# Grouping the small tiled matmuls of an mLSTM step: four sample updates and four sample numerators in front of the z projection

### What is the reference?

```python
num = einsum('bhts,bhsv->bhtv', s, v) + w_inter[..., None] * einsum('bhtd,bhdv->bhtv', q, C)
h = num / maximum(abs(den), exp(-m_t))[..., None]
kw = k * w_state[..., None]
C_new = decay[..., None, None] * C + einsum('bhsd,bhsv->bhdv', kw, v)
# then per-head norm of h, sigmoid(o) * h * silu(z), branch projections, merge, w_out, residual, RMSNorm
```

### Which lines change?

The four 32-row updates of a chunk are issued together, into NUM, a PJ bank (a new use, "su", in the rotation between o and z), CU0 and CU1. The four 32-column numerators follow at once, and z after them. The order of a chunk's end was: o, updates 0 and 1, scores, y transpose, z, updates 2 and 3, numerator, sample numerators, first half of the prompt update. It becomes: o, scores, y transpose, four updates, sample numerators, z, numerator, first half of the prompt update. VectorE's four state updates now all stand behind its mask. As "su" takes a place in the rotation of two PJ banks, z uses the bank that o used.

```diff
@@ -434,6 +435,7 @@
             if c == 15:
                 pj(("k", h, 16), "A", ("k", h))
             pj(("o", h, c), "A", ("o", h))
+            pj(("su", h, c), "D")
             pj(("z", h, c), "A", ("z", h))
     tp(("y", NH - 1, 16))
     tp(("y", NH - 1, 0))
@@ -497,11 +499,12 @@
     def cu_pos(h, c, dc):
         if dc >= 2:
-            return 132 * h + 2 + 8 * c + dc - 2
-        return 132 * h + dc if c == 0 else 132 * h + 8 * c + dc
-
-    def cus_pos(h, c, dc):
-        return 132 * h + 8 * c - 4 + dc
+            return N_CU * h + 2 + 7 * c + dc - 2
+        return N_CU * h + dc if c == 0 else N_CU * h + 7 * c + dc
+
+    def cus_pos(h, c, r):
+
+        return N_CU * h + 7 * c - 3 + (0, None, 1, 2)[r]
     def CH(h, c):
@@ -616,27 +619,36 @@
                 ins = e.matmul(out=ST[:, 256 + 8 * t:264 + 8 * t], lhsT=G3[0:36, c0:c1], rhs=cfs("sel"), start=True, stop=True)
             ins.then_inc(pe_wcol, 1)
-        def cu_bank(n):
-            if n >= 2:
-                e.wait_ge(dve_cu, n - 1)
-            return CU[n % 2]
+        def cu_bank(h, c, dc):
+
+            if dc >= 2:
+                e.wait_ge(dve_cu, cu_pos(h, c, dc - 2) + 1)
+            elif c > 0:
+                e.wait_ge(dve_cu, cus_pos(h, c, dc + 2) + 1)
+            elif h > 0:
+                e.wait_ge(dve_cu, cu_pos(h - 1, 16, dc + 2) + 1)
+            return CU[dc % 2]
         def chunk_update(h, c, dc0):
             for dc in range(dc0, dc0 + 2):
-                b = cu_bank(cu_pos(h, c, dc))
+                b = cu_bank(h, c, dc)
                 if c == 0:
                     e.matmul(out=b[:, :], lhsT=kwE[:, dc * 128:(dc + 1) * 128], rhs=vmeta[:, :], start=True, stop=True).then_inc(pe_cu, 1)
                 else:
                     e.matmul(out=b[:, :], lhsT=kw[c % 2][:, dc * 128:(dc + 1) * 128], rhs=vt[c % 2][:, :], start=True, stop=True).then_inc(pe_cu, 1)
-        def sample_update(h, c, r0):
+        def sample_update(h, c):
             e.wait_ge(act_vm, 4 * h + step_i(c) + 1)
+            if CH(h, c) > 1:
+                e.wait_ge(dve_yln, CH(h, c) - 1)
+            b1 = bank(("su", h, c))
+            e.wait_ge(dve_cu, cu_pos(h, c - 1, 3) + 1)
             d0 = 128 * step_dc(c)
-            for r in range(r0, r0 + 2):
-                b = cu_bank(cus_pos(h, c, r))
-                e.matmul(out=b[:, :], lhsT=kwE[32 * r:32 * r + 32, d0:d0 + 128], rhs=vm[step_i(c) % 2][32 * r:32 * r + 32, :], start=True, stop=True,
-                         tile_position=(32 * r, 0)).then_inc(pe_cu, 1)
+            for r in range(4):
+                ins = e.matmul(out=(NUM, b1, CU[0], CU[1])[r][:, :], lhsT=kwE[32 * r:32 * r + 32, d0:d0 + 128], rhs=vm[step_i(c) % 2][32 * r:32 * r + 32, :],
+                               start=True, stop=True, tile_position=(32 * r, 0))
+                ins.then_inc(pe_pj if r == 1 else pe_cu, 1)
         def y_transpose(h, c):
             tp_bank(("y", h, c))
@@ -686,8 +698,7 @@
             for dc in range(4):
                 ins = e.matmul(out=ST[:, 136:137], lhsT=q[:, dc, t0:t0 + 128], rhs=nbP[:, 4 * h + dc:4 * h + dc + 1], start=False, stop=(dc == 3))
             ins.then_inc(pe_nd, 1)
-            if CH(h, c) > 1:
-                e.wait_ge(dve_yln, CH(h, c) - 1)
+            e.wait_ge(dve_cu, cus_pos(h, c, 0) + 1)
             e.matmul(out=NUM[:, :], lhsT=SWT[:, :], rhs=vt[c % 2][:, :], start=True, stop=False)
             for dc in range(4):
                 e.wait_ge(act_cb, 4 * CH(h, c) - 3 + dc)
@@ -754,14 +765,13 @@
             if c == 15:
                 tokens("k", h, 16)
             tokens("o", h, c)
-            sample_update(h, c, 0)
             scores(h, c)
             if c > 1:
                 y_transpose(h, c - 1)
+            sample_update(h, c)
+            sample_num(h, c)
             tokens("z", h, c)
-            sample_update(h, c, 2)
             mlstm(h, c)
-            sample_num(h, c)
             chunk_update(h, c, 0)
         def pool_tile(j, t):
@@ -1271,20 +1282,23 @@
                     e.wait_ge(act_cb, 4 * CH(h, c) - 3 + dc)
                 e.wait_ge(pe_cu, n + 1)
                 if c == 0:
-                    e.tensor_copy(out=cst[:, dc, :], in_=CU[n % 2][:, :]).then_inc(dve_cu, 1)
+                    e.tensor_copy(out=cst[:, dc, :], in_=CU[dc % 2][:, :]).then_inc(dve_cu, 1)
                 else:
-                    e.scalar_tensor_tensor(out=cst[:, dc, :], in0=cst[:, dc, :], scalar=decb[:, 4 * c + h:4 * c + h + 1], in1=CU[n % 2][:, :],
+                    e.scalar_tensor_tensor(out=cst[:, dc, :], in0=cst[:, dc, :], scalar=decb[:, 4 * c + h:4 * c + h + 1], in1=CU[dc % 2][:, :],
                                            op0=ALU.mult, op1=ALU.add).then_inc(dve_cu, 1)
-        def sample_state(h, c, r0):
+        def sample_state(h, c):
             cst = Css[(CH(h, c) - 1) % NSC]
+            key = ("su", h, c)
             e.wait_ge(pool_cs, CH(h, c))
-            for r in range(r0, r0 + 2):
-                n = cus_pos(h, c, r)
-                e.wait_ge(pe_cu, n + 1)
+            for r in range(4):
+                if r == 1:
+                    e.wait_ge(pe_pj, pj_done(key))
+                else:
+                    e.wait_ge(pe_cu, cus_pos(h, c, r) + 1)
                 dcol = 4 * (17 + 4 * r + step_i(c)) + h
-                e.scalar_tensor_tensor(out=cst[:, r, :], in0=cst[:, r, :], scalar=decb[:, dcol:dcol + 1], in1=CU[n % 2][:, :],
-                                       op0=ALU.mult, op1=ALU.add).then_inc(dve_cu, 1)
+                e.scalar_tensor_tensor(out=cst[:, r, :], in0=cst[:, r, :], scalar=decb[:, dcol:dcol + 1], in1=(NUM, bank_of(key), CU[0], CU[1])[r][:, :],
+                                       op0=ALU.mult, op1=ALU.add).then_inc(dve_pj if r == 1 else dve_cu, 1)
         def y_norm(h, c):
             e.wait_ge(act_GR, CH(h, c))
@@ -1351,10 +1365,9 @@
             if c > 1:
                 y_norm(h, c - 1)
             chunk_state(h, c - 1, 2)
-            sample_state(h, c, 0)
             e.wait_ge(pe_S, CE(h, c))
             e.tensor_tensor(out=SWT[:, :], in0=ST[:, 0:128], in1=cfs("maskP"), op=ALU.mult).then_inc(dve_mask, 1)
-            sample_state(h, c, 2)
+            sample_state(h, c)
             e.wait_ge(pe_nd, CE(h, c))
             n4 = slice(4 * h, 4 * h + 4)
             e.wait_ge(dve_nb, CE(h, c - 1))
```

More of the change, by code:

```diff
@@ L24 @@
 N_SET = 5
+N_CU = 116
 def place_of(s, t):
@@ L907, in tensor_program @@
         e.wait_ge(act_pj, pj_free[P3_FIRST - 1][1])
-        e.wait_ge(dve_cu, 132 * NH)
+        e.wait_ge(dve_cu, N_CU * NH)
+        e.wait_ge(dve_pj, pj_read(("su", NH - 1, 16)))
         e.wait_ge(dve_ylnE, NH)
```

### What does the profiler show before the change?

The page is one execution under the profiler, slowest core; times in us unless marked ns, Lnnn a source line. Parts: engine busy times, 40 slices in busy tenths (PEclk is TensorE's granted clock), DMA queues, the critical chain, the costliest instruction groups (busy, mean ns, idle before and its releaser), DMA issues.

```text
span 1507.2 us, 27993 instructions; the slowest of 8 cores (1495.3 to 1507.2 us)
## 1 busy us (share of the span) xinstructions
PE 1407.2 (93%) x8392; PEld 654.0 (43%) x8392; DVE 740.8 (49%) x1472; ACT 665.6 (44%) x1283; POOL 411.3 (27%) x390
## 2 busy tenths in 40 slices
PE   4688699999999999999999999999987999799996
PEld 2344354444444444444444444444433445344452
DVE  2342522567665556665655773756751222124425
ACT  3445313556565555664656555566540111112112
POOL 3111001334343444443443533543440000000001
PEclk9899889999999999999999999999988999899998
DMA  9696015355766589666686874875787236725406
GB/s 181 147 200 111 17 70 105 112 182 176 181 204 184 150 227 240 184 189 179 176 202 192 234 183 146 220 212 177 226 210 165 85 91 149 176 84 199 157 25 204
DMA packets 135995, 246.90 MB, mean 164 GB/s; under 512 B 9099, under 2 KB 48907, under 8 KB 135834
## 3 DMA queue, kind: packets, MB, share of 16 engines
q1 hardware_dynamic: 95758, 205.70, 42.6%
q0 software_dynamic: 40096, 39.41, 18.2%
HBM read 191.11 MB, written 94.11 MB: 189 GB/s over the span
## 4 chain that ended last, share of the span: by engine, by line
PE 84%; DMA 6%; DVE 4%; issue 3%; ACT 2%; SPq 1%; POOL 1%; DVEq 0%; ACTq 0%; POOLq 0%
PE PJ L570 30%; PE PJ L586 7%; PE CU L630 4%; PE NUM L694 3%; PE CU L638 3%; PE CU L877 3%; PE PJ L877 3%; PE PJ L850 2%; PE NUM L850 2%; PE CU L850 2%; PE SN L877 2%; PE CU L802 1%; PE ST L675 1%; PE SN L714 1%; PE CU L570 1%
## 5 line engine op out<-in xcount | busy, mean ns | idle before, releaser
L570 PE MATMUL PJ<-ring,hnT 128*128 128x512 bf16 x2256 | 522.4, 379 | 2.6 <-ACT GE L961 2.6
L570 PEld LDWEIGHTS PJ<-ring,hnT 128*128 128x128 bf16 x2256 | 216.6, 98 | 250.0 <-issue 7.7
L1286 DVE SCALAR_TENSOR_TENSOR Css<-Css,decb,CU 128x512 f32<-128x512 f32 x256 | 180.0, 745 | 124.1 <-PE CU L638 124.1
L1276 DVE SCALAR_TENSOR_TENSOR Cst<-Cst,decb,CU 128x512 f32<-128x512 f32 x256 | 179.9, 744 | 114.0 <-PE CU L630 112.2
L1532 POOL TENSOR_SCALAR to<-to 128x512 f32<-128x512 f32 x64 | 95.4, 1491 | 303.6 <-ACT to L961 303.6
L1035 ACT ACTIVATE Cbf<-Cst,decb 128x512 bf16<-128x512 f32 x256 | 170.3, 714 | 7.8 <-DVE Cst L1274 5.4
L1077 ACT ACTIVATE GR<-zs,sm 128x512 f32<-128x512 f32 x64 | 46.2, 722 | 233.4 <-POOL sm L1539 233.4
L1515 POOL CAST Csb<-Css 128x2048 bf16<-128x2048 f32 x64 | 120.8, 1887 | 3.0 <-DMA Css<-sC 3.0
L586 PE MATMUL PJ<-hnT,ring 128*128 128x512 bf16 x512 | 113.8, 379 | 0.2 <-ACT qT L961 0.2
L1535 POOL TENSOR_TENSOR zs<-to,zs 128x512 f32<-128x512 f32 x64 | 81.4, 1272 | 43.1 <-ACT zs L961 43.1
L1506 POOL TENSOR_SCALAR rs<-ss 128x1 f32<-128x1 f32 (+1 forms) x34 | 6.6, 194 | 289.9 <-ACT sqy L1152 204.9
(11 more groups left out here) (298 smaller groups left out, 2062.9 us busy)
## 6 DMA issues: line engine op xcount, KB each, us to landing
Css<-sC SPq DMA_DIRECT2D x64, 1024.0 KB, 9.1
C_s<-Css SPq DMA_DIRECT2D x64, 1024.0 KB, 5.8
ring<-w_in POOLq DMA_DIRECT2D x28, 1024.0 KB, 14.0
yTs<-ysp SPq DMA_DIRECT2D x32, 512.0 KB, 6.1
xt<-xp SPq DMA_DIRECT2D x16, 512.0 KB, 7.8
ysp<-yTb SPq DMA_DIRECT2D x16, 512.0 KB, 4.0
ypS<-ypsp SPq DMA_DIRECT2D x32, 256.0 KB, 4.0
xr<-xp SPq DMA_DIRECT2D x16, 512.0 KB, 5.4
```

The lines of the kernel that those rows point to most:

```text
L570: ins = e.matmul(out=b[:, :], lhsT=hnT[:, kc, c0:c1], rhs=w[:, kc, :], start=(kc == 0), stop=(kc == 7))
L1276: e.scalar_tensor_tensor(out=cst[:, dc, :], in0=cst[:, dc, :], scalar=decb[:, 4 * c + h:4 * c + h + 1], in1=CU[n % 2][:, :], op0=ALU.mult, ...
L1286: e.scalar_tensor_tensor(out=cst[:, r, :], in0=cst[:, r, :], scalar=decb[:, dcol:dcol + 1], in1=CU[n % 2][:, :], op0=ALU.mult, op1=ALU.add ...
```

### What were the times without the change?

| | before |
| --- | --- |
| time, median of 3 runs | 1509.44 us (1508.78 to 1514.28) |
| profiled execution, time | 1508.76 us |
| its span, slowest core | 1507.2 us |
| cores, shortest to longest span | 1495.3 to 1507.2 us |
| TensorE matmul busy | 1407.2 us (93%) |
| VectorE / ScalarE / GpSimd busy | 49% / 44% / 27% |
| granted TensorE clock, slowest core | 0.973 |
| the chain that ended last | PE 84%, DMA 6%, DVE 4%, issue 3%, ACT 2% |
| 32-row sample updates, L638 | x256, 51.0 us busy |
| 32-column sample numerators, L714 | x256, 25.6 us busy |
| TensorE's waits for others, 270 to 1115 us | 3.3 us in all |

### What was expected?

TensorE was taken to bound the kernel between about 270 and 1115 us. Packing saves 33 us, z's wait gives back 5, so 28 us in sum: 1481 us, range 1471 to 1494.

### Did it help?

New time over old: 1.0144, so slower.

The changed kernel takes 1532.57 us (median of 4 runs, 1531.81 to 1533.84), the kernel before 1510.26 us beside it. The ratio is 1.0144, with a 95% interval of 1.0122 to 1.0166. Runs in which the cores of a die showed a lower granted clock, and took longer for it, are left out of all times and ratios here. The profiled execution of after took 1531.87 us, its slowest core 1530.3 us, at a granted clock of 0.973, as before.

The account below looks back on a forecast made before the run.

Parts of the forecast that it names:

- The packing saves TensorE 0.52 us a chunk: TensorE's updates and numerators at a chunk's end: grouped together they cost 0.74 us instead of 1.26, 33 us in 64 chunks.
- slot: TensorE's time for one tiled pair: 0.42 us, one stream of 0.22 and about 0.10 for each change of tile shape.
- the new group of updates and numerators: TensorE's four updates and four sample numerators standing together: two streams and three changes of tile shape, 0.74 us.
- The change of shape behind the transposes: One of the three tile-shape changes around TensorE's updates and numerators, each taken as about 0.10 us.
- All four updates ahead of z bring the statistics up to 0.5 us forward: Numerator's statistics: no longer behind the second pair's updates, they start up to 0.5 us sooner, with most of ScalarE's chain.
- z waits 0.1 us for the read of o in 48 chunks, 5 us: z in o's old PJ bank: it waits for ScalarE's read of o, 0.1 us in chunks without a q block.
- The strongest way to the other side: VectorE's four updates do not advance the statistics; o's read, z and numerator loop in about 11.1 us, 1511 us; no separate chance.

### Why was the prediction wrong?

The forecast was 1481 us (1471 to 1494) with a chance of 0.90 for faster; measured were 1532.57 us, 1.0144 times the time before. It foresaw that the regrouped matmuls spare TensorE work and that z would wait a little for o's read, and it let the numerator's statistics come sooner; the last is what failed. The main cause: freed from the second pair's updates, VectorE reaches a one-column multiply-and-maximum just when GpSimd multiplies the gates of o and z, and is held until that product ends, 1.28 us at the median instead of 0.21. The numerator's statistics stand behind it, and the order of the reads and z's new bank make the rest of the chunk wait for them. With that one operation written with a single tensor input and nothing else changed, the kernel took 1496.7 us.

- **The packing saves TensorE 0.52 us a chunk: right in kind, somewhat too large.** The four 32-row updates in four banks do run side by side (starts within 0.01 us, 0.37 to 0.39 us each), and one slot and one change of tile shape went. In the kernel in which TensorE hardly waits (nothing held ahead of the statistics, o read ahead of the casts) the commonest chunk is 10.61 us, against 11.04 before: 0.43 us, or 27.5 us in 64 chunks, not 33. The mis-sized term is the new group of updates and numerators: it cost 0.80 us in that chunk where the forecast had 0.74, and more in others. The change of shape behind the transposes costs about 0.14 us there, not 0.10. In before the first matmul behind such a change starts about 0.1 us later than in an unbroken row (756.15 where 756.05 was due). TensorEngine Tiling (Array Packing) in the Trainium skill (Key Properties) says that changing the tile mode drains the engine; these late starts agree with it.
- **All four updates ahead of z bring the statistics up to 0.5 us forward: this is the step that failed.** The statistics start 0.74 us behind the numerator's end, where before they started 0.61 us behind it. VectorE was indeed done with the updates earlier, but the forecast took the small operations as lasting what they did before (0.21 us), and did not look at what GpSimd does in that moment. Before, the held one ran right behind the product: at 749.98, with the product from 748.62 to 749.89. After, z goes straight into the numerator without a pair of updates between them, so the product reaches 0.80 us beyond the numerator's end (753.80 to 754.60) instead of 0.39, and the small operation falls under it.
- **z waits 0.1 us for the read of o in 48 chunks, 5 us: the wait was seen, its size was not, and two others were missed.** z waited 11.3 us in all, the transposes of k 17.3 us, the third q block 5.0 us. The last two hang on the same statistics: between the numerator and the transposes of k the sample numerators had covered 0.4 us, and they were moved away. The moved numerators are not a second cause, though: with them alone put back the kernel took 1533.5 us, and z's wait for the read of o grew to 32.1 us. Nor is z's wait all due to the hold: with the hold gone and nothing else changed, z still waited 11.6 us for the read of o, and the chunk took 10.85 us, not 10.61. That z takes the bank of o costs more than the forecast allowed, hold or no hold.
- **The strongest way to the other side was named: four updates in a row do not bring the statistics forward, and o's read, z and the numerator close a loop of about 11.1 us, 1511 us.** The statistics did stay late and this loop did close, but not for that reason. In spite of four updates in a row VectorE reached the small operation 0.45 us ahead of the numerator's end (753.35 and 753.80), where before it came 0.48 us behind it (749.98 and 749.50); GpSimd's product is what held it. Nor would 1511 us have been a loss: it lies within half a per cent of 1509.44, an outcome with a chance of 0.07, and slower had 0.03. The loop measures 11.46 us: 8.03 from the numerator's end to the end of o's read (7.90 before), 0.25 from there to z, and 3.18 from z's start to the numerator's end. The 7.90 of before and the 3.18 alone make 11.08.
- **Where the gain went.** The product's hold on one operation separates 1532.6 from 1496.7 us. With the statistics issued ahead of the held operation instead, the kernel took 1502.2 us. With o's read ahead of the casts as well it took 1518.1 us, since a 128x4 scaling now fell under the product (1.25 us instead of 0.23). With that moved behind the statistics too, the ratio to the kernel before was 0.9866, which is 1489 us at 1509.44: that is what the regrouping is worth with these edits, against the 1481 us forecast.

SBUF — State Buffer in the Trainium skill (Who interferes with whom) states the rule that fits this: VectorE's second SBUF port is GpSimd's only one, an operation of VectorE with two SBUF inputs contends with a GpSimd instruction that reads SBUF, and whoever issues first has the shared pair of ports for the whole instruction. The trace agrees, to 0.02 us in the ends of the two instructions. The same section of the Trainium skill lets an operation with at most one SBUF input outside the two-port modes go free. The trace agrees: the one-input form took 0.27 us under the product. VectorE: DVE Perf Modes in the Trainium skill (Mode 2×_2P) allows such a mode to operations with a single source, with source and destination in SBUF and their outermost non-unit dimension even, or odd and equal. The four-column scaling was held for 1.25 us, which fits; no run shows the mode itself.

What stays open: the shares of bank wait and hold do not add up one by one, as each edit moves the product and VectorE against each other. A kernel with a bank of its own for z and the hold left in was not run. Why the change of shape behind the transposes costs more in some chunks than in others is not known.

### What carries over to other kernels?

When a kernel's busiest engine shows no waits, ask how much slack the loop through the other engines has; here TensorE's own work fell from 11.04 to 10.61 us a chunk, but the loop that z's new bank closed was 10.85 us long, and 11.46 us with the hold, so work taken off TensorE became waits. Before moving work on VectorE, lay GpSimd's row of the timeline beside it: here an operation of 0.21 us took 1.28 us, the whole of its partner's duration, once it fell under it, and "busy" showed this wait as work. Move such small operations behind the statistics, or write them with one tensor input and look whether that form is free: the one-column form was (0.27 us), the four-column scaling was not (1.25 us). After every edit look at the operation next to the moved one as well.

### What did the runs show of the hardware that was not expected?

- A 128x1 operation with two tensor inputs in SBUF took 1.277 us at the median, and up to 1.317 us, under GpSimd's 128x512 product (1.27 us), and 0.205 to 0.222 us outside it; the profile counts all of it as busy, with 0.5 us of idle time in front of all 64.
- A 128x4 float32-to-bfloat16 scaling with one tensor input was held as well (median 1.255 us, minimum 0.229), while a 128x1 float32 operation with one tensor input and two per-partition scalars was not (0.261 to 0.275 us in 64 chunks).
- Two 128x512 state updates with the second input in PSUM, at 748.20 in before, ran into the same product (from 748.62) and took 1.41 us; all 256 of before took 0.739 to 0.750 us each.
- The statistics can start 0.11 us behind the end of the matmul that they wait for; from the end of ScalarE's read to the z matmul that it releases were 0.25 us.
